# Token and weight sums of a fast-matrix-product FFN spread between VectorE's adds, and mask building moved into the mixer

## The edit

The first token parts of steps 1 and 2 are made in turns instead of one step after the other. The half sums 7 and 4, the quarter sums of steps 6, 7, 4, 5 and 3 no longer stand ahead of pairs 1, 2 and 3: a new function lays them inside pairs 1 to 4, one batch after the A adds and one after the second inner adds. The first weight sums go from ahead of pair 1 to ahead of pair 2. GpSimd's constants and VectorE's level masks are built at the start of the mixer and no longer in pairs 1 and 2, their scratch moves, and the page rows are computed ahead of pair 10.

```diff
...
@@ -196,7 +196,7 @@
-        SCRAP = BIG[:, 18576:18576 + 6 * P]
+        SCRAP = BIG[:, 19056:19056 + 6 * P]

@@ -321,9 +321,9 @@
 
             return ff * (SU_AT[NP] + 35) + SU_AT[NP] + 5 * j + (1, 2, 3, "rest", 4).index(i) + 1
 
-        X_ORDER = [(1, 0), (1, 1), (1, 3), (1, 2), (2, 0), (2, 1), (2, 3), (2, 2), 5, 6, 7, 4]
-        X_ORDER += [(o, i) for o in (6, 7, 4, 5) for i in (0, 1, 3)] + [(3, 0), (3, 1), (3, 3), (3, 2)]
-        X_ORDER += [(o, 2) for o in (6, 7, 4, 5)]
+        X_ORDER = [(o, i) for i in (0, 1, 2, 3) for o in (1, 2)] + [5, 6, 7, 4]
+        X_ORDER += [(o, i) for o in (6, 7) for i in (0, 1, 3)] + [(6, 2), (7, 2)]
+        X_ORDER += [(o, i) for o in (4, 5) for i in (0, 1, 3, 2)] + [(3, i) for i in (0, 1, 3, 2)]
         for j in range(7):
             X_ORDER += [("down", j, 1), ("down", j, 2), ("down", j, 3)] + ([("rows", 5)] if j == 4 else [])
             X_ORDER += [("down", j, 4)] + {1: [("rows", 7)], 2: [("rows", 6)], 3: [("rows", 4)]}.get(j, [])
@@ -572,6 +576,8 @@
             for i in range(31):
                 link(G.memset(BITS[:, 1 + i:2 + i], 1 << (30 - i)))
             G.memset(BITS[:, 32:33], 0).then_inc(consts, 1)
+
+        def pool_loads(pool):
             with nc.allow_non_contiguous_dma(reason="page ids and bounds, one element per partition"):
                 pool.dma_start(PGI[:, :], I["page_table"].rearrange("(g h) n -> (h n) g", h=2)).then_inc(pages_in, 16)
                 for r in range(2):
@@ -592,10 +598,7 @@
             pool.wait_ge(pgx_ready, 1)
             for r in range(4):
                 gather_keys(r)
-            link(G.memset(CAUSAL[:, :], 0.0))
-            link(G.affine_select(out=CAUSAL[:, P:2 * P], in_=CAUSAL[:, P:2 * P], compare_op=ALU.is_ge, fill=-MASKED,
-                                 base=0, pattern=[[-1, P]], channel_multiplier=1))
-            link(G.iota(IOTA[:, :], [[1, TOPK]], base=1, channel_multiplier=0, allow_small_or_imprecise_dtypes=True))
+            pool_consts(pool, G, link)
             G.memset(SDECF, NEG).then_inc(sdec_filled, 1)
             G.memset(QB[:, :, :, :], 0.0).then_inc(qb_zero, 1)
             nc_ok = nc.allow_non_contiguous_dma(reason="eight sample columns")
@@ -1226,8 +1229,8 @@
             link(V.tensor_scalar(sh, bits, lv, None, ALU.logical_shift_right))
             link(V.tensor_scalar(eq, sh, 1.0, None, ALU.is_equal))
             link(V.tensor_tensor(LEVELS[:, lv, :], eq, SCRAP[:, 384:512], ALU.mult))
-            if lv < 6:
-                return
+
+        def dve_pages(dve, V, link):
             dve.wait_ge(pages_in, 16)
             pf = PG[:, 0:4]
             link(V.tensor_scalar(pf, PGI[:, :], 8.0, None, ALU.mult))
@@ -1246,6 +1249,8 @@
                 scale(n)
             dve.wait_ge(lb_sig, 1)
             link(V.tensor_scalar(LB[:, 3, :], LB[:, 2, :], -1.0, 1.0, ALU.mult, ALU.add))
+            for lv in range(7):
+                dve_consts(dve, V, link, lv)
             def turned(b):
                 rows = P if b < BLK else NB
                 dve.wait_ge(k_turned, b + 1)
@@ -2316,7 +2321,7 @@
                         ins = V.tensor_tensor(x_part(o, 2), x_quarter(o, 1, 1), x_quarter(o, 0, 1), ALU.subtract)
                     ins.then_inc(x_sums, 1)
 
-            def half_sums(ff):
+            def half_sums(ff, which):
 
                 if ff:
                     dve.wait_ge(ln_done, 7)
@@ -2324,12 +2329,29 @@
                     dve.wait_ge(x_ready, 18)
                 x11, x12 = (ACTS[:, 0:KH, TH * i:TH * i + TH] for i in range(2))
                 x21, x22 = (ACTS[:, KH:DT, TH * i:TH * i + TH] for i in range(2))
-                V.tensor_tensor(x_outer(5), x12, x11, ALU.subtract).then_inc(x_sums, 1)
-                dve.wait_ge(x_sums, x_count(ff, 5))
-                V.tensor_tensor(x_outer(6), x22, x_outer(5), ALU.subtract).then_inc(x_sums, 1)
-                V.tensor_tensor(x_outer(7), x22, x12, ALU.subtract).then_inc(x_sums, 1)
-                dve.wait_ge(x_sums, x_count(ff, 6))
-                V.tensor_tensor(x_outer(4), x21, x_outer(6), ALU.subtract).then_inc(x_sums, 1)
+                for o in which:
+                    if o == 5:
+                        ins = V.tensor_tensor(x_outer(5), x12, x11, ALU.subtract)
+                    elif o == 6:
+                        dve.wait_ge(x_sums, x_count(ff, 5))
+                        ins = V.tensor_tensor(x_outer(6), x22, x_outer(5), ALU.subtract)
+                    elif o == 7:
+                        ins = V.tensor_tensor(x_outer(7), x22, x12, ALU.subtract)
+                    else:
+                        dve.wait_ge(x_sums, x_count(ff, 6))
+                        ins = V.tensor_tensor(x_outer(4), x21, x_outer(6), ALU.subtract)
+                    ins.then_inc(x_sums, 1)
+
+            def first_sums(ff, p, i):
+
+                if p == 1:
+                    half_sums(ff, (7, 4)[i:i + 1])
+                elif p == 2:
+                    quarter_sums(ff, (6, 7)[i], (0, 1, 3))
+                elif p == 3:
+                    quarter_sums(ff, (4, 5)[i], (0, 1, 3, 2))
+                elif p == 4:
+                    quarter_sums(ff, 3, ((0, 1), (3, 2))[i])
 
             def weight_sums(ff, m, q, part):
 
@@ -2441,8 +2463,10 @@
                         outer_add(ff, p, e, "A")
                 if ff and p == 0:
                     centre(6)
+                first_sums(ff, p, 0)
                 for e in range(2):
                     inner_add(ff, p, e, 1)
+                first_sums(ff, p, 1)
                 for e in range(2):
                     dve.wait_ge(ffn_mm, up_count(ff, p, 3, e))
                     outer_add(ff, p, e, "D")
@@ -2603,8 +2627,9 @@
                 if ff:
                     dve.wait_ge(ln_done, 6)
                     dve.wait_ge(d_pv, 1)
-                quarter_sums(ff, 1, (0, 1, 3, 2))
-                quarter_sums(ff, 2, (0, 1, 3, 2))
+                for i in (0, 1, 2, 3):
+                    quarter_sums(ff, 1, (i,))
+                    quarter_sums(ff, 2, (i,))
                 for p in range(NP):
                     if p:
                         head(ff, p - 1)
@@ -2612,21 +2637,15 @@
                         if ff:
                             sqsum(6)
                             scale(6)
-                        half_sums(ff)
+                        half_sums(ff, (5, 6))
+                    elif p == 2:
                         weight_sums(ff, 0, 0, 0)
+                    elif p == 3:
+                        dve.wait_ge(ffn_mm, up_count(ff, 2, 4, 1))
                         for o in (6, 7):
-                            quarter_sums(ff, o, (0, 1, 3))
-                    if p == 2:
-                        if ff == 0:
-                            for lv in range(7):
-                                dve_consts(dve, V, link, lv)
-                        for o in (4, 5):
-                            quarter_sums(ff, o, (0, 1, 3))
-                        quarter_sums(ff, 3, (0, 1, 3, 2))
-                    if p == 3:
-                        dve.wait_ge(ffn_mm, up_count(ff, 2, 4, 1))
-                        for o in (6, 7, 4, 5):
                             quarter_sums(ff, o, (2,))
+                    elif p == 10 and ff == 0:
+                        dve_pages(dve, V, link)
                     up_pair(ff, p)
                 head(ff, NP - 1)
                 for j in range(7):
@@ -2794,7 +2813,7 @@
                 for i, name in enumerate(("ln1_g", "ln1_b", "ln2_g", "ln2_b", "ln3_g", "ln3_b")):
                     pool.dma_start(PARAMS[:, i, :], I[name][0].rearrange("(k p) -> p k", p=P)).then_inc(params_in, 16)
             inner_sums(0, 1)
-            pool_consts(pool, G, link)
+            pool_loads(pool)
             ffn(0)
             pool_mixer(pool, G, link)
             mixer_sums(0)
```

More of the change, by code:

```diff
@@ L562, in pool_consts @@
             link(G.memset(TRI[0:64, 64:P], 0.0))
+            link(G.memset(CAUSAL[:, :], 0.0))
+            link(G.affine_select(out=CAUSAL[:, P:2 * P], in_=CAUSAL[:, P:2 * P], compare_op=ALU.is_ge, fill=-MASKED,
+                                 base=0, pattern=[[-1, P]], channel_multiplier=1))
+            link(G.iota(IOTA[:, :], [[1, TOPK]], base=1, channel_multiplier=0, allow_small_or_imprecise_dtypes=True))
             link(G.memset(ROW63[:, :], 0.0))
```

## What the kernel has to compute

```python
def swiglu(x, wg, wu, wd):
    return (jax.nn.silu(x @ wg) * (x @ wu)) @ wd

def ffn_sublayer(x, wg, wu, wd, g, b):
    return layer_norm(DN_ALPHA * x + 0.5 * swiglu(x, wg, wu, wd), g, b)

hp = ffn_sublayer(yp, ffn1_wg[l], ffn1_wu[l], ffn1_wd[l], ln1_g[l], ln1_b[l])
mp, kp, vp, kip, sp = mixer_prompt(hp, ...)      # top-k attention, recurrence, causal masks
hp = layer_norm(DN_ALPHA * hp + mp, ln2_g[l], ln2_b[l])
yp = ffn_sublayer(hp, ffn2_wg[l], ffn2_wu[l], ffn2_wd[l], ln3_g[l], ln3_b[l])
```

## Baseline

| | before |
|---|---|
| median of 3 runs | 2547.89 us |
| the profiled execution's own time | 2551.21 us |
| its span | 2549.4 us |
| PE (TensorE matmul) busy | 2415.7 us, 95% |
| PEld (weight load) busy | 1989.3 us, 78% |
| DVE (VectorE) busy | 1700.7 us, 67% |
| ACT (ScalarE) busy | 700.5 us, 27% |
| POOL (GpSimd) busy | 861.7 us, 34% |
| chain that ended last, by engine | PE 83%, DVE 12%, issue 2%, ACT 2%, POOL 1% |

### Its profile

One profiled execution on the slowest core, in us unless ns is written; L12 is line 12 of the kernel. 1 busy time (PEld: TensorE's weight loads), 2 busy tenths in 40 slices (PEclk: granted clock), 3 DMA queues, 4 the chain that ended last, 5 costly groups with the idle time before them and its releaser, 6 DMA issues.

```text
span 2549.4 us, 33820 instructions
## 1 busy us (share of the span) xinstructions
PE 2415.7 (95%) x12457; PEld 1989.3 (78%) x12457; DVE 1700.7 (67%) x2840; ACT 700.5 (27%) x1416; POOL 861.7 (34%) x908
## 2 busy tenths in 40 slices
PE   8999999999999999999998899999799999999997
PEld 6888888878887657887776777766688888878886
DVE  6766566578952387897788866325666656666885
ACT  1122222200023266662222245503222222210014
POOL 6444554435551101110000121412155444544561
PEclk9999999999999999999999889999899999999998
DMA  4131213365201313320000111102021312166311
GB/s 133 51 100 57 85 58 100 127 227 182 79 22 33 89 42 92 100 83 1 18 2 1 48 25 43 39 1 66 0 92 58 100 50 92 59 221 222 112 43 67
DMA packets 136929, 192.35 MB, mean 75 GB/s; under 512 B 18472, under 2 KB 85144, under 8 KB 136512
## 3 DMA queue, kind: packets, MB, share of 16 engines
q1 hardware_dynamic: 129328, 169.71, 19.8%
q0 software_dynamic: 7440, 20.49, 3.0%
HBM read 160.12 MB, written 30.06 MB: 75 GB/s over the span
## 4 chain that ended last, share of the span: by engine, by line
PE 83%; DVE 12%; issue 2%; ACT 2%; POOL 1%; DMA 0%; SPq 0%; DVEq 0%; ACTq 0%; POOLq 0%
PE ps L1908 36%; PE ps L2002 14%; PE ps L699 8%; PE ps L704 6%; PE ps L1036 4%; PE ps L766 2%; PE ps L924 2%; PE ps L898 2%; PE ps L2005 2%; PE ps L744 1%; PE ps L825 1%; PE ps L757 1%; PE ps L911 1%; DVE aux L1481 1%; DVE big L1343 1%
## 5 line engine op out<-in xcount | busy, mean ns | idle before, releaser
L1908 PE MATMUL ps<-big 128*128 128x258 f32 x1728 | 407.4, 384 | 20.8 <-DVE big L2329 11.4
L1908 PEld LDWEIGHTS ps<-big 128*128 128x128 f32 x1728 | 330.5, 192 | 72.8 <-issue 23.1
L2173 ACT ACTIVATE down_weights<-ps 128x258 f32<-128x258 f32 x370 | 142.8, 386 | 717.5 <-PE ps L1908 717.5
L2402 DVE TENSOR_TENSOR down_weights<-ps,down_weights 128x258 f32<-128x258 f32 x340 | 144.3, 425 | 292.5 <-ACT down_weights L2173 207.5
L699 PE MATMUL ps<-acts,weight_ring 128*128 128x344 f32 x768 | 236.5, 459 | 0.0
L2002 PE MATMUL ps<-big,aux 128*128 128x258 f32 x840 | 195.7, 388 | 16.2 <-DVE big L2507 15.2
L699 PEld LDWEIGHTS ps<-acts,weight_ring 128*128 128x128 f32 x768 | 142.4, 191 | 78.1 <-issue 12.7
L2702 POOL TENSOR_TENSOR big<-weight_ring 128x256 f32<-128x256 f32 (+1 forms) x104 | 83.9, 807 | 348.4 <-PE ps L1908 308.9
L2002 PEld LDWEIGHTS ps<-big,aux 128*128 128x128 f32 x840 | 162.1, 194 | 42.9 <-DVE big L2507 16.8
L704 PE MATMUL ps<-weight_ring,acts 128*128 128x256 f32 (+3 forms) x864 | 179.2, 362 | 0.0
L704 PEld LDWEIGHTS ps<-weight_ring,acts 128*128 128x128 f32 (+1 forms) x864 | 142.2, 180 | 26.5 <-issue 1.3
(11 more groups left out here) (436 smaller groups left out, 4573.7 us busy)
## 6 DMA issues: line engine op xcount, KB each, us to landing
big<-scratch_hidden SPq DMA_DIRECT2D x12, 2838.0 KB, 10.7
weight_ring<-ffn_wg SPq DMA_DIRECT2D x22, 1024.0 KB, 7.8
weight_ring<-ffn_wu SPq DMA_DIRECT2D x22, 1024.0 KB
weight_ring<-ffn_wd SPq DMA_DIRECT2D x8, 2816.0 KB, 9.9
scratch_hidden<-down_weights SPq DMA_DIRECT2D x40, 516.0 KB, 2.8
down_weights<-ffn_wd SPq DMA_DIRECT2D x4, 2816.0 KB, 20.7
weight_ring<-w_in SPq DMA_DIRECT2D x9, 1024.0 KB, 5.4
big<-x_prompt SPq DMA_DIRECT2D x8, 512.0 KB, 5.5
```

The lines of the kernel that those rows point to most:

```text
L1908: last = M(PS[:, 3 * e + bank, 0:TQ], lhs[:, i, :], rhs[:, i, :], start=begin and i == 0, stop=end and i == n - 1, skip_group_check=True)
L2173: A(st(e, c), PS[:, 3 * e, 0:TQ], ACT.Copy).then_inc(cp_done, 1)
L2402: V.tensor_tensor(out, PS[:, 3 * e + bank, 0:TQ], st(e, part), ALU.add).then_inc(add_done, 1)
```

## Forecast, written ahead of the run

TensorE was taken to bound the kernel, with only its waits for sums or PSUM banks to win or lose: 2547.9 - 2.2 + 1.0 = 2546.7 us. The forecast given was 2546.5 us, range 2541.5 to 2549.5.

## On the chip

The edit hardly moved the run time (+0.31%).

The changed kernel takes 2557.9 us (median of 6 runs, 2556.37 to 2559.85), beside 2547.78 us before in the same runs. The ratio is 1.0031 with a 95% interval of 1.0021 to 1.0041: slower, by about 8 us by the ratio and by 10.1 us by the two medians. The profiled execution took 2556.37 us.

A forecast was written before the change was run, and what follows sets the result against it.

The forecast's parts named there:

- what the batch ahead of the D adds costs: Pair 3, both FFNs: four sums of 0.69 us end the D add at 103.5, costing 0.4 us there.
- its less likely way: Pairs 3 and 4, both FFNs: D adds hold TensorE 1.5 us or more each, clock falls, 2554 us; slower: 0.06.
- The 3.6 us wait of pair 3 stays: First FFN, pair 3: TensorE's 3.6 us wait, read as waiting for GpSimd's inner weight sums, remains.
- Making the first parts of the two steps in turns wins 2.2 us: Pair 0, first FFN only: step 2's part 1 comes two sums earlier, so TensorE's 2.2 us token wait goes.
- Masks and constants move into the mixer for nothing: From pairs 1 and 2 into the mixer, where VectorE idles 63.92 us and GpSimd 60.45 us: no gain.

## Review

### Why the prediction was wrong

The forecast was 2546.5 us (2541.5 to 2549.5), no change that counts; the kernel became slower by 0.31% (ratio 1.0031, 1.0021 to 1.0041), 2557.9 us beside 2547.78.

**The main cause.** Four of VectorE's token sums, those of outer step 5, were laid into pair 3 ahead of its D adds, the adds that free the PSUM bank of the next pair's first product. They ran from 98.96 to 103.47 us, beside GpSimd's weight sums; TensorE was through with pair 3 at 101.41 us and stood 2.4 us, and again 2.4 us at the same place in the second FFN, where the granted clock then fell (0.66 over 5 us, 1.00 before the change). Over both FFNs pairs 3 and 4 became 9.9 us longer in the two traces; 1.4 us of that is a stretch in which the kernel before kept the full clock after a wait of 3.6 us, as none of the other five traces did there, and some 8.5 us are the change's. Three kernels, run beside the kernel before at 2551.3 us, show the cause. With only these four sums moved behind the adds the kernel took 2554.14 us: the ratio fell from 1.0031 to 1.0009 (1.0001 to 1.0018) and the wait was gone. With the sums of pairs 3 and 4 back in their old places, and the rest of the change kept, it took 2548.88 us, 0.9997 (0.9986 to 1.0008). With the sums of steps 4 and 5 laid into pair 3 and nothing else changed it took 2559.64 us, 1.0042 (1.0027 to 1.0057).

**The step that failed: what the batch ahead of the D adds costs.** The forecast saw this collision and priced it at 0.4 us in pair 3. Two of its numbers were wrong.

- *The length of the batch.* It took 0.69 us for a sum, from a stretch of the timeline in which GpSimd idled, and 2.8 us for four. In pair 3 GpSimd is at work: the sums took 1.17, 1.10, 1.11 and 1.21 us and the batch 4.5 us. Behind GpSimd's sums, in the kernel with the batch moved, they took 0.69 to 0.70 us each.
- *The time at which the bank is wanted.* It read 103.47 us from a row of the timeline that was the second product of the next pair. The first one lay in the row above, which merges eight matmuls from 101.73 on into one: two products, the second of which starts at 102.60 us. The bank was wanted 0.87 us earlier than forecast.

The trace of the kernel before had the longer price too, earlier in the same pair:

```profile
87.95 1.22 DVE L2316 TENSOR_TENSOR big<-big 128x516 f32<-128x516 f32 x1
...
88.58 1.17 POOL L2705 TENSOR_TENSOR big<-aux 128x256 f32<-128x256 f32 x1
```

Counted from TensorE's products, the batch began within 0.2 us of the forecast's time, and the two errors, 1.7 and 0.87 us, make up the wait of 2.4 us. The fall of the clock after the wait, 1.7 us in the second FFN's pair 4, stood in the forecast only as a part of its less likely way.

The forecast named a second way, slower to 2554 us by sums that run longer beside GpSimd, by held D adds and a falling clock, with a chance of 0.06 for all that is slower. In the main it was the one that came, except that it had pair 4 held for 1.5 us or more as well, which became only 0.36 us longer in the first FFN.

**"The 3.6 us wait of pair 3 stays": nearly.** It grew to 4.1 us, which costs 0.5 us in each FFN. Two short sums left the stretch, VectorE's weight sum of 1.75 us moved up, and a sum of GpSimd's ran beside it and took 1.72 us, where it had taken 1.18. That TensorE waits for this sum is read from its place: it ends 0.1 us before TensorE goes on, before and after the change. No run took this wait away alone. With the four sums moved behind the adds it was still there, and pair 3 took 18.26 us where it had taken 17.71 (in the second FFN 18.25, beside 17.98 with the sums in their old places); that is at most half of the 2.3 us by which that kernel stayed slower, and the rest was not found.

**"Making the first parts of the two steps in turns wins 2.2 us": right in the wait, a little less in the sum.** The wait is gone from every kernel that has the new order. The stretch up to pair 1 became 1.5 us shorter: the four products there now start 1.1 us apart, where those behind the old wait started 0.9 us apart.

**"Masks and constants move into the mixer for nothing": right for the mixer.** VectorE is through with the masks at 798 us and waits until 855.67, GpSimd until 840.25. The forecast had not asked what GpSimd would do in the time that it got back in pair 1. With the masks moved and nothing else the kernel took 2554.22 us beside 2551.3, ratio 1.0017 (1.0007 to 1.0026): GpSimd began pair 2's weight sums beside VectorE's bulk of token sums, three of which stretched from 0.69 to as much as 1.75 us, and TensorE waited 4.0 us in pair 1. In the changed kernel the bulk is spread and that wait is 0.2 us.

What stays open: why the mixer takes 1004.4 to 1004.8 us in some traces and 999.1 to 1000.6 in others, with and without the masks; why the clock fell after the 2.4 us wait in the second FFN and not in the first, in both kernels that have this wait; and the part of the 2.3 us named above.

### What to carry to other kernels

Work laid "between the adds" is not free merely because the adding engine idles there: it must stand behind every add that frees a bank which is wanted soon, and here the same four sums cost TensorE 2.4 us ahead of the D adds and no wait behind them. Take an operation's duration from a stretch in which the neighbours run that will run beside it. Before reading the time at which a resource is wanted from a merged row, count its instructions: eight matmuls were two products, and the second was the one that mattered.

### What the runs showed of the hardware

A VectorE sum of two SBUF operands (128x516, float32) took 0.69 us alone, 1.10 to 1.23 us among GpSimd's 128x256 sums in pair 3 of the changed kernel, and 1.64 to 1.75 us among its 128x512 sums in pair 1 of the kernel with only the masks moved; the 128x256 sums took 0.72 to 0.74 us alone and mostly 1.17 to 1.19 us there. Not every such sum is stretched. Where VectorE's began 0.12 us ahead of GpSimd's, it kept its 0.69 us, and GpSimd's took 1.15 (changed kernel, pair 3):

```profile
95.21 0.69 DVE L2321 TENSOR_TENSOR big<-big 128x516 f32<-128x516 f32 x1
95.33 1.15 POOL L2721 TENSOR_TENSOR big<-weight_ring 128x256 f32<-128x256 f32 x1 [2.06 <-PE ps L1913]
```

In the batch ahead of the D adds it was the other way round: the first sum began at 98.96 us, 0.10 us after one of GpSimd's, and took 1.17. It looks as if the sum that begins second waits for the first, so that the two engines take turns; this is argued from the rows, and no run tested it. VectorE's adds with a PSUM operand kept their time beside the same GpSimd sums: the changed kernel, pair 3:

```profile
98.17 0.72 POOL L2724 TENSOR_TENSOR big<-aux 128x256 f32<-128x256 f32 x1
98.62 0.43 DVE L2424 TENSOR_TENSOR down_weights<-ps,down_weights 128x258 f32<-128x258 f32 x1 [0.44 <-ACT down_weights L2178]
```

The Trainium skill says in "GPSIMD Engine Reference", section "Specifications", that GpSimd's SBUF interfaces are shared with VectorE and contended by VectorE instructions with two SBUF inputs. These rows agree: 0.69 against 1.10 to 1.23 us with two SBUF inputs; with one input from PSUM it is 0.43 us either way.
